# Attention output computed transposed, with V as the stationary operand

**Profiler page.** The page is one execution under the profiler, slowest core; times in us unless marked ns, Lnnn a source line. Parts: engine busy times, 40 slices in busy tenths (PEclk is TensorE's granted clock), DMA queues, the critical chain, the costliest instruction groups (busy, mean ns, idle before and its releaser), DMA issues. The chain is left out here.

```text
span 12164.4 us, 123264 instructions; the slowest of 8 cores (12036.2 to 12164.4 us)
## 1 busy us (share of the span) xinstructions
PE 7338.2 (60%) x37118; PEld 3518.6 (29%) x37280; DVE 4412.1 (36%) x9162; ACT 3697.3 (30%) x6126; POOL 1286.6 (11%) x1485
## 2 busy tenths in 40 slices
PE   2377777775773334332775656647757777775776
PEld 2233333332331112111332222213323333332333
DVE  0122222224563343333554444445542222222454
ACT  0334333333222111213323222232233443334222
POOL 0000000001221011010221000012210000000221
PEclk5656555557885556555887555568765555655777
DMA  9300000001210000000221000012110000000221
GB/s 161 53 4 4 4 4 4 4 1 18 23 18 9 9 1 9 2 7 6 23 23 20 4 5 5 4 11 25 21 17 4 4 4 4 4 4 4 23 22 38
DMA packets 337855, 186.09 MB, mean 15 GB/s; under 512 B 273088, under 2 KB 316608, under 8 KB 336448
## 3 DMA queue, kind: packets, MB, share of 16 engines
q0 software_dynamic: 320960, 150.50, 10.4%
q1 hardware_dynamic: 16256, 27.72, 0.7%
HBM read 320.26 MB, written 8.39 MB: 27 GB/s over the span
## 5 line engine op out<-in xcount | busy, mean ns | idle before, releaser
L303 PE MATMUL ps<-sb 128*128 128x512 bf16 (+12 forms) x25374 | 5937.0, 382 | 3871.4 <-DMA sb<-l_w_up 933.2
L303 PEld LDWEIGHTS ps<-sb 128*128 128x128 bf16 (+2 forms) x25536 | 2455.5, 118 | 6391.7 <-issue 5428.0
L319 DVE SCALAR_TENSOR_TENSOR sb<-ps,sb 128x512 f32<-128x512 f32 (+6 forms) x3992 | 2450.1, 661 | 1649.1 <-ACT sb L307 1345.9
L300 PE MATMUL ps<-sb 128*128 128x129 bf16 (+2 forms) x11744 | 1570.3, 295 | 950.4 <-DVE sb L325 578.9
L307 ACT ACTIVATE sb<-ps 128x1024 bf16<-128x1024 f32 (+4 forms) x1595 | 1508.8, 953 | 1651.1 <-PE ps L303 1326.5
L300 PEld LDWEIGHTS ps<-sb 128*128 128x128 bf16 (+1 forms) x11744 | 1063.1, 132 | 2249.4 <-issue 2231.6
L313 POOL TENSOR_TENSOR sb<-sb 128x410 bf16<-128x410 f32 (+3 forms) x754 | 783.0, 1039 | 6885.8 <-ACT sb L323 4653.6
L307 ACT ACTIVATE sb<-ps,sb 128x410 f32<-128x410 f32 (+2 forms) x1300 | 789.8, 608 | 2366.9 <-PE ps L303 2094.5
L325 DVE COPY sb<-ps 128x258 f32<-128x258 f32 (+3 forms) x462 | 183.9, 398 | 2734.1 <-PE ps L300 2639.3
L323 ACT ACTIVATE sb<-ps 128x128 bf16<-128x128 f32 (+3 forms) x914 | 349.4, 382 | 2262.8 <-PE ps L303 2260.9
L307 ACT ACTIVATE sb<-sb 128x410 f32<-128x410 f32 (+8 forms) x1173 | 680.7, 583 | 275.0 <-DVE sb L319 205.3
(11 more groups left out here) (17 smaller groups left out, 413.6 us busy)
## 6 DMA issues: line engine op xcount, KB each, us to landing
sb<-l_ada_w POOLq DMA_DIRECT2D x32, 1536.0 KB, 17.8
sb<-l_w_up POOLq DMA_DIRECT2D x176, 256.0 KB, 4.4
sb<-l_w_down POOLq DMA_DIRECT2D x88, 256.0 KB, 3.7
sb<-l_w_in POOLq DMA_DIRECT2D x64, 256.0 KB, 4.8
sb<-x SPq DMA_DIRECT2D x16, 512.0 KB, 4.6
sb<-l_w_out POOLq DMA_DIRECT2D x32, 256.0 KB, 3.9
out<-sb SPq DMA_DIRECT2D x16, 512.0 KB, 2.6
sb<-l_w_in POOLq DMA_DIRECT2D x8, 512.0 KB, 5.7
```

Of the source, the lines that this page charges most:

```text
L300: self.P.op("pe", lambda e: e.matmul(out, lhsT, rhs, start=start, stop=stop, skip_group_check=True), R, W, pesync=pesync)
L303: self.P.op("pe", lambda e: e.matmul(out, lhsT, rhs, start=start, stop=stop), R, W, pesync=pesync)
L319: self.P.op(eng, lambda e: e.scalar_tensor_tensor(out=out, in0=in0, scalar=sc, in1=in1, op0=op0, op1=op1), R, W)
```

**Timings so far.**

| quantity | value |
|---|---|
| median of 3 runs | 12131.63 us (12060.15 to 12259.02) |
| the profiled execution: time, span | 12165.96 us, 12164.4 us |
| TensorE busy | 7338.2 us (60%) |
| VectorE busy | 4412.1 us (36%) |
| ScalarE busy | 3697.3 us (30%) |
| mean granted TensorE clock, core 0 | 0.638 |
| matmuls of line 300, 128x129 and 128x65 among them | x11744, 1570.3 us busy |

**Computes.**

```python
def diff_core(q, k, v, lam):
    s = jnp.einsum('bqhcd,bkhcd->bhcqk', q, k).astype(jnp.float32) * (DA_HEAD_DIM ** -0.5)
    p = jax.nn.softmax(s, axis=-1)
    w = p[:, :, 0] - lam * p[:, :, 1]
    return jnp.einsum('bhqk,bkhe->bqhe', w.astype(v.dtype), v)
...
    def finish(o):
        b, t = o.shape[:2]
        return (rmsnorm(o, subln_g) * (1.0 - lam_init)).reshape(b, t, -1) @ w_out
...
def sink_attention(q, k, v, sink_f, mask):
    s = jnp.einsum('bqhgd,bkhd->bhgqk', q, k).astype(jnp.float32) * (SW_HEAD_DIM ** -0.5)
    if mask is not None:
        s = jnp.where(mask[None, None, None], s, NEG)
    sink_col = jnp.broadcast_to(sink_f[None, :, :, None, None], s.shape[:-1] + (1,))
    p = jax.nn.softmax(jnp.concatenate([s, sink_col], axis=-1), axis=-1)[..., :-1]
    return jnp.einsum('bhgqk,bkhd->bqhgd', p.astype(v.dtype), v)
```

**Change tried.** The attention product is written with V as the stationary operand and the exponentials as the moving one, 512 columns at a time, so its output has the head dimension on the partitions. A second matmul of the same exponentials with a matrix of ones gives the sum of the exponentials on every partition. The division, the difference of the components and the normalisation act on 128x512 tiles; the sum of squares over the head dimension is one more matmul with ones, and the gain is a column. The transposes are gone. In layer 2 the V of a head is loaded and projected twice side by side, and every tile of the band is multiplied for all four query tiles.

```diff
-        Vaug = self.sb([128, 18, AW + 1], BF16)
+        Vt = self.sb([128, 18, 128], BF16)
         aT = self.sb([128, NT], BF16)
         tq = [self.P.tile() for _ in range(5)]
         tk = [self.P.tile() for _ in range(5)]
         tv = [self.P.tile() for _ in range(5)]
         ta = [self.P.tile() for _ in range(5)]
-        self.memset("pool", Vaug[:, :, DV:DV + 1], 1.0, [], tv)
         q32r = self.ring(2, [128, 512])
         tmpr = self.ring(4, [128, 512])
         misc = self.ring(2, [128, 512], psum=True)
         sring = self.ring(2, [128, 1024], psum=True)
-        accA = self.ps([128, 512])
-        accB = self.ps([128, 512])
+        accO = self.ps([128, 512])
+        accZ = self.ps([128, 512])
         tacc = [self.P.tile(), self.P.tile()]
         ering = self.ring(3, [128, 1024], BF16)
-        oring = self.ring(2, [128, 2, 4, AW + 1])
-        o2ring = self.ring(2, [128, 4, 128])
-        smallr = self.ring(4, [128, 16])
-        onr = self.ring(3, [128, 128])
+        rring = self.ring(2, [128, 512])
+        if da:
+            o0ring = self.ring(2, [128, 512])
+            oring = self.ring(2, [128, 512])
+            sqring = self.ring(2, [128, 512], BF16)
...
-        def proj_v(wb, wt, col0, ncol):
+        def proj_v(wb, wt, col0):
             for g in range(5):
                 tts = list(range(g * 4, min(g * 4 + 4, 18)))
                 n = len(tts)
                 pb, pt = misc.next()
                 for i, t_ in enumerate(tts):
                     for kc in range(8):
-                        self.mm(pb[:, i * 128:i * 128 + ncol], self.hT[:, kc, t_ * 128:(t_ + 1) * 128],
-                                wb[:, kc, col0:col0 + ncol], kc == 0, kc == 7, [self.th[blk_of(t_ * 128)], wt], [pt])
-                self.cp("act", Vaug[:, g * 4:g * 4 + n, 0:ncol],
-                        pb[:, :n * 128].rearrange("p (a b) -> p a b", a=n)[:, :, 0:ncol], [pt], [tv[g]])
+                        self.mm(pb[:, i * 128:(i + 1) * 128], self.hT[:, kc, t_ * 128:(t_ + 1) * 128],
+                                wb[:, kc, col0:col0 + 128], kc == 0, kc == 7, [self.th[blk_of(t_ * 128)], wt], [pt])
+                self.cp("act", Vt[:, g * 4:g * 4 + n, :], pb[:, :n * 128].rearrange("p (a b) -> p a b", a=n), [pt], [tv[g]])
 
...
-                    self.dma("pool", wb[:, :, 256:320], wv[:, :, 1280 + g * 64:1280 + (g + 1) * 64], W=[wt])
+                        self.dma("pool", wb[:, :, 256 + i * 64:256 + (i + 1) * 64], wv[:, :, 1280 + g * 64:1280 + (g + 1) * 64],
+                                 W=[wt])
                     proj_fm(wb, wt, 128, KT, tk)
-                    proj_v(wb, wt, 256, 64)
+                    proj_v(wb, wt, 256)
...
-            def combine(qi, ob, ot):
-                q0, q1, w, nq, isctx, qt0, kts, last = ginfo[qi]
-                o2, o2t = o2ring.next()
-                sm, smt = smallr.next()
+            def finish(qi, c, o0):
+                q0, q1, w, isctx, qt0, kts = ginfo[qi]
+                rb, rt = rring.next()
                 if da:
-                    self.recip(sm[:, 0:nq], ob[:, 0, 0:nq, DV], [ot], [smt])
-                    self.recip(sm[:, 4:4 + nq], ob[:, 1, 0:nq, DV], [ot], [smt])
-                    self.ts("dve", sm[:, 4:4 + nq], sm[:, 4:4 + nq], nlam[:, 0:1], 0.0, ALU.mult, ALU.add, [smt, tl], [smt])
-                    self.memset("dve", sm[:, 8:12], 0.0, [], [smt])
-                    for qs in range(nq):
-                        self.ts("dve", o2[:, qs, :], ob[:, 0, qs, 0:DV], sm[:, qs:qs + 1], 0.0, ALU.mult, ALU.add,
-                                [ot, smt], [o2t])
-                        self.stt("dve", o2[:, qs, :], ob[:, 1, qs, 0:DV], sm[:, 4 + qs:5 + qs], o2[:, qs, :], ALU.mult, ALU.add,
-                                 [ot, smt, o2t], [o2t])
-                        jb, jt = onr.next()
-                        self.act(jb[:], o2[:, qs, :], AF.Square, [o2t, smt], [jt, smt], accum=sm[:, 8 + qs:9 + qs])
-                    self.act(sm[:, 12:12 + nq], sm[:, 8:8 + nq], AF.Sqrt, [smt], [smt], bias=EPS, scale=1.0 / 128)
-                    self.recip(sm[:, 12:12 + nq], sm[:, 12:12 + nq], [smt], [smt])
-                else:
-                    for c in range(2):
-                        hq = 2 * u + c
-                        self.ts("dve", sm[:, c * 4:c * 4 + nq], ob[:, c, 0:nq, DV], esink[:, hq:hq + 1], 0.0, ALU.add, ALU.add,
-                                [ot, tconst], [smt])
-                    self.recip(sm[:, 0:8], sm[:, 0:8], [smt], [smt]) if nq == 4 else [
-                        self.recip(sm[:, c * 4:c * 4 + nq], sm[:, c * 4:c * 4 + nq], [smt], [smt]) for c in range(2)]
-                    for qs in range(nq):
-                        for c in range(2):
-                            self.ts("dve", o2[:, qs, c * 64:(c + 1) * 64], ob[:, c, qs, 0:DV], sm[:, c * 4 + qs:c * 4 + qs + 1], 0.0,
-                                    ALU.mult, ALU.add, [ot, smt], [o2t])
-                for qs in range(nq):
-                    if da:
-                        nb_, nt_ = onr.next()
-                        self.stt("dve", nb_[:], o2[:, qs, :], sm[:, 12 + qs:13 + qs], subg[:], ALU.mult, ALU.mult,
-                                 [o2t, smt, tconst], [nt_])
-                        src, srct = nb_[:], nt_
-                    else:
-                        src, srct = o2[:, qs, :], o2t
+                    self.recip(rb[:, :w], accZ[:, :w], [tacc[1]], [rt])
+                    if c == 0:
+                        ob_, ot_ = o0ring.next()
+                        self.tt("dve", ob_[:, :w], accO[:, :w], rb[:, :w], ALU.mult, [tacc[0], rt], [ot_])
+                        return (ob_, ot_)
+                    ob0, ot0 = o0
+                    o1, o1t = oring.next()
+                    self.tt("dve", o1[:, :w], accO[:, :w], rb[:, :w], ALU.mult, [tacc[0], rt], [o1t])
+                    self.stt("dve", o1[:, :w], o1[:, :w], nlam[:, 0:1], ob0[:, :w], ALU.mult, ALU.add, [o1t, ot0, tl], [o1t])
+                    sq, sqt = sqring.next()
+                    self.act(sq[:, :w], o1[:, :w], AF.Square, [o1t], [sqt])
                     pb, pt = misc.next()
-                    self.mm(pb[:, 0:128], src, self.ident[:], True, True, [srct], [pt])
-                    self.cp("act", aT[:, q0 + qs * 128:q0 + (qs + 1) * 128], pb[:, 0:128], [pt], [ta[qi]])
+                    self.mm(pb[:, :w], self.ones_bf[:], sq[:, :w], True, True, [sqt], [pt])
+                    self.act(rb[:, :w], pb[:, :w], AF.Sqrt, [pt, rt], [rt], bias=EPS, scale=1.0 / 128)
+                    self.recip(rb[:, :w], rb[:, :w], [rt], [rt])
+                    self.stt("dve", aT[:, q0:q1], o1[:, :w], subgc[:, 0:1], rb[:, :w], ALU.mult, ALU.mult,
+                             [o1t, rt, tconst], [ta[qi]])
+                    return None
+                hq = 2 * u + c
+                self.ts("dve", rb[:, :w], accZ[:, :w], esink[:, hq:hq + 1], 0.0, ALU.add, ALU.add, [tacc[1], tconst], [rt])
+                self.recip(rb[:, :w], rb[:, :w], [rt], [rt])
+                self.tt("dve", aT[c * 64:(c + 1) * 64, q0:q1], accO[c * 64:(c + 1) * 64, :w], rb[c * 64:(c + 1) * 64, :w],
+                        ALU.mult, [tacc[0], rt], [ta[qi]])
+                return None
 
...
-                    for qs in range(nq):
-                        if not (da or isctx or kt >= 16 or abs(kt - (qt0 + qs)) <= 1):
-                            continue
-                        accb = accA if qs < 2 else accB
-                        col = (qs % 2) * AW
-                        st_flag = (qs // 2) not in started
-                        started.add(qs // 2)
-                        self.mm(accb[:, col:col + AW], eb[:, i * 512 + qs * 128:i * 512 + (qs + 1) * 128],
-                                Vaug[:, kt, 0:AW], st_flag, kt == last[qs],
-                                [et, tv[kt // 4]], [tacc[qs // 2]], sgc=True)
+                    self.mm(accO[:, :w], Vt[:, kt, :], eb[:, i * 512:i * 512 + w], kt == kts[0], kt == kts[-1],
+                            [et, tv[kt // 4]], [tacc[0]])
+                    self.mm(accZ[:, :w], self.ones_bf[:], eb[:, i * 512:i * 512 + w], kt == kts[0], kt == kts[-1],
+                            [et], [tacc[1]])
                 if pi + 2 >= len(kts):
-                    for half in range((nq + 1) // 2):
-                        n = min(2, nq - half * 2)
-                        self.cp("dve", ob[:, c, half * 2:half * 2 + n, 0:AW],
-                                (accA if half == 0 else accB)[:, 0:n * AW].rearrange("p (a b) -> p a b", a=n),
-                                [tacc[half]], [ot])
-                    if c == 1:
-                        combine(qi, ob, ot)
+                    o0 = finish(qi, c, o0)
```

More of the change, by code:

```diff
@@ L375, in build @@
                 d[p + "lam"] = self.din(p + "lam", [128, 4, 64])
-                d[p + "subg"] = self.din(p + "subg", [128, 128])
+                d[p + "subgc"] = self.din(p + "subgc", [128, 1])
             elif k == 1:
@@ L688, in phase_attn @@
```

(100 more changed lines are left out.)

**Estimate beforehand.** TensorE was taken to bound the main loop of layers 0 and 3, with the clock deciding. -325 us there and +90 us in layer 2 gave about 11,950 us, range 11,650 to 13,150 us.

**After the run.** The kernel now needs 3.6% more time.

The changed kernel takes 12634.63 us (median of 10 runs, 12428.24 to 12732.42), the kernel before 12093.48 us beside it. The ratio is 1.0364 with a 95% interval of 1.0294 to 1.0434: slower by about 440 us. Some executions of either kernel run a per cent or more longer at a lower granted clock; the ratio leaves them out, while the medians, 541 us apart, hold them.

The account below looks back on a forecast made before the run.

Parts of the forecast that it names:

- -325 us for layers 0 and 3: Layers 0 and 3, 64 query blocks: loop 4.4 us less each, 5.1 with the end, if the clock rises.
- +90 us for layer 2: Layer 2: attention columns grow from 65 to 1,024 per tile, costing +90 us with the clock up.
- The forecast's way to a slower kernel: Layers 0 and 3: 64-row score matmuls hold the clock at 0.50, kernel takes about 13,100 us; chance of slower 0.38.
- the chance of 0.38 given to "slower": Whole kernel: chances were 0.36 faster, 0.26 within 2%, 0.38 slower.
- +250 us: Layer 2: cost of the added attention columns if the clock is not up.
- forecast 2.6 and 1.45: Layers 0 and 3, pair of key tiles: six matmuls 2.6 us at 1.2 GHz; exponential's round trip about 1.45 at 2.4 GHz.
- not 4.4 us: Layers 0 and 3, loop of a query block: 4.4 us less, the clock rising after two or three pairs.
- the forecast's prices: Layers 0 and 3, per pair of key tiles: 2.6 us at the low clock, about 1.45 us at 2.4 GHz.
- 4.4 us after the first component and 11.4 us after the second: Layers 0 and 3, block ends: new stop of about 4.4 us, then 11.4 us, against 15.5 us before.
- -0.7 us a block: Layers 0 and 3, ends of query blocks: nearly a wash, -45 us over 64 blocks.

**Why the prediction was wrong.**

Forecast were 11,950 us and a range of 11,650 to 13,150 us. The measured 12,635 us lies inside that range because it is wide: the sum behind the forecast went the other way. It added -325 us for layers 0 and 3 and +90 us for layer 2 to the old time of 12,132 us, which makes about 11,900 (the forecast rounds it to 11,950). The forecast's way to a slower kernel, the clock held at 0.50 by the score matmuls of layers 0 and 3, did not happen either, so the chance of 0.38 given to "slower" came true by luck, for another reason.

- **Main cause: layer 2.** Its attention stage went from 1,457 to 1,851 us, 394 of the 440 us. With layer 2 alone put back to the old attention, the kernel is at 1.0067 times the old time (1.0006 to 1.0129) and the stage at 1,450 us. The failed step is the forecast's term of +90 us for this layer. It took the clock to be at the 2.4 GHz level, but most of the loops ran at 0.50 (the mean over the stage stayed at 0.58). For the clock down the forecast had +250 us, without its working, and that was short too. The layer makes 64 component runs, each one pass over the key tiles for a block of 512 queries and one component. From first to last attention matmul these loops took 403 us together before and 729 us after. Of that TensorE was busy 292 and 610 us, so the +326 us are nearly all matmul time. The stops between the runs, which the term left out, added some 40 us (270 to 310 us).
- **What in layer 2 costs it.** The loop of a component run in the middle of the sequence grew from 7.0 to 12.8 us: each key tile now streams 512 columns with V and 512 with ones, where 65 columns for each query tile that sees it were enough. Restricting a band tile to those query tiles took about 145 us off the stage; summing the exponentials of the last tile alone took 184 us off (the two overlap). Summing the first tile alone, which also lets the reciprocal run beside the last matmuls, took 366 us off and the kernel to 1.0009 times the old time (0.9926 to 1.0091). So columns and reciprocal stops both lie on the path in full. The reciprocals are hardly a new cost on balance, since two stops of 5.6 us replace gaps of 9.3 and 1.3 us; the columns are.
- **The clock in layer 2.** The forecast gave no reason for a higher clock in this layer, and the kernel before had the same mean of 0.58 there. The loop can run at the higher level: where it began at 1.00 behind the projections it kept it, and took 6.67 us instead of 10.3 to 10.7. But each stop that follows, with TensorE idle for some 5 us, brought it to 0.50, and it stayed there. Unused full-height matmuls placed in the stops raised it to 0.92 and more, yet in nearly every run it was at 0.50 again a few us later, and the stage gained only 20 to 70 us. Whether the masks' waits or the rest of the stop do that was not separated.
- **Layers 0 and 3: mechanism right, size off.** As forecast, the clock rose after two or three pairs and fell at both ends, and a pair took 2.79 us at 0.50 and 1.50 us at 1.00 (forecast 2.6 and 1.45). But the loops of a block fell from 34.1 to 32.3 us, 1.8 us and not 4.4 us. The old loop was priced at 18 pairs of 1.98 us, 35.6 us: a stretch of 33.70 us had been divided by its 17 exponentials, though it holds 18 pairs of attention matmuls. That is 1.5 us of the miss; the rest, 1.1 us, is the new loop, 32.3 us where the forecast's prices give 31.2. Unused matmuls in the stop after the first component made the second component 13.05 us instead of 16.2 us long, which shows what that stop, with TensorE idle for 3.9 us, takes back by way of the clock.
- **The ends were forecast well.** 4.4 us after the first component and 11.4 us after the second were expected; 4.3 and 11.1 us were measured, together the 15.5 us of before. (The forecast booked -0.7 us a block for this, while its own figures, 15.8 against 15.5, make +0.3.) Taking the transposes away brought nothing, because a reciprocal of 3.35 us on 512 columns now stands in each of the two stops, and the end of a block keeps its two loads of a function table on ScalarE, 1.28 us each.
- **Left open.** A block of layer 0 is 1.8 us shorter, 58 us over its 32 blocks, yet the stage is level (2,357 and 2,355 us). About 30 of these are found: in two of the eight units of the old kernel the first block ran with the clock up (a component in 11.5 us instead of 17.6 us, 12 us in all), and in the changed one the two component runs on the context lie 3.5 us apart instead of 1.3 us (18 us over the eight units). The remaining 40 us or so of the loss lie outside layer 2 and were not isolated. In the profiled execution of the changed kernel every core ran 19 to 33% of layer 0, of layer 3 or of both at a granted clock of 0.81, and a layer with it lasted 30 to 60 us longer than on cores without (layer 3: 2,271 us on core 0, 2,220 us on core 2); before it was at most 4% of these layers. That would be enough, but it need not come from the change: with only the first tile summed, layers 0 and 3 being the same, six per cent of the execution at most were at 0.81.

**What to carry to other kernels.**

Turning a matmul so that its output needs no transpose also changes which dimension is streamed: count the streamed columns of every variant of the loop, a sparse one above all, where a band that sees 128 to 384 queries now pays for 512. A sum by a matmul with ones costs as much as the product itself, and a normalisation over a full tile puts its slowest instruction, here a reciprocal of 3.35 us, between two runs that share one copy of the accumulators (a second copy was not tried). Book the clock stage by stage: where the rows show 0.50 before the change and stops of some us remain, price the new matmuls at 0.50.

**What the runs showed of the hardware that was not expected.**

A TensorE that the profile shows busy throughout can stay at the 1.2 GHz level. The old loop of layer 0 stayed at 0.50 through 33.7 us without a pause, but the same loop ran at 1.00 in two of the eight units, where it began with the clock up, as this window of the kernel before shows:

```profile
1100.00:1105.00 5.00, 4.66 (x41) 2.32 (x40) 0.42 (x1) 4.13 (x5) 0.00 (x0) 1.00 0.00 0
```

A component run begun so took 11.5 us instead of 17.6 us. In the other six units the clock was up only at the start of the first run, whose mean was 0.54 to 0.56. The Trainium skill, "TensorE: Matmul & The Clock Gate", "Part 1: The HAM clock gate", says that the default state is throttled and that activity releases it; the trace agrees for the new loop, but busy time as the profile counts it did not release it in the old one.

A granted clock of 0.81 appeared on all eight cores in the feed-forward block behind layer 1 of the changed kernel, for 24 to 55% of that stage; on core 0 the stage took 956 us, against 889 us before. A stretch of it:

```profile
5860.00:5930.00 70.00, 68.95 (x317) 34.41 (x318) 49.66 (x80) 18.34 (x32) 14.16 (x16) 0.81 0.18 24
```

The same section of that page describes a peak-current limit that takes a die to 13/16 of the clock once three of its cores run dense matmuls; 0.81 agrees with it. It did not come every time: in the profiled execution of the kernel before, whose code for this stage is the same, no core ran any of it at 0.81. That this level also took back what the unused matmuls had gained in layers 0 and 3 fits the stage times by core, but was not tried by itself.
